# Two rows of the experts' result combined, turned and weighted later, behind the low parts of the first query weights

**Profile.** The page is one execution under the profiler, slowest core; times in us unless marked ns, Lnnn a source line. Parts: engine busy times, 40 slices in busy tenths (PEclk is TensorE's granted clock), DMA queues, the critical chain, the costliest instruction groups (busy, mean ns, idle before and its releaser), DMA issues.

```text
span 1565.4 us, 20051 instructions
## 1 busy us (share of the span) xinstructions
PE 1528.0 (98%) x7806; PEld 1237.8 (79%) x7806; DVE 1060.8 (68%) x1709; ACT 854.2 (55%) x1455; POOL 267.8 (17%) x337
## 2 busy tenths in 40 slices
PE   9999999999999999999999999999999999999998
PEld 8877777788877888888877766888878988888786
DVE  4267977865469999899887687574666333343895
ACT  5278776544555888888854434334544333332652
POOL 1000014531244100000073111111201000122320
PEclk9999999999999999999999999999999999999999
DMA  6122122114547999999943111031122232322995
GB/s 232 66 81 75 61 64 72 55 55 151 215 162 217 358 422 420 422 421 423 342 172 108 54 55 54 28 108 54 59 77 81 81 108 81 108 91 62 282 255 165
DMA packets 84929, 250.30 MB, mean 160 GB/s; under 512 B 7616, under 2 KB 10080, under 8 KB 72544
## 3 DMA queue, kind: packets, MB, share of 16 engines
q1 hardware_dynamic: 71520, 216.27, 38.4%
q0 software_dynamic: 6688, 17.85, 4.2%
q10 hardware_dynamic: 6624, 14.88, 2.5%
HBM read 236.39 MB, written 12.60 MB: 159 GB/s over the span
## 4 chain that ended last, share of the span: by engine, by line
PE 78%; DVE 12%; DMA 5%; ACT 3%; issue 1%; POOL 0%; SPq 0%; DVEq 0%; POOLq 0%; ACTq 0%
PE bank L113 71%; PE bank L122 4%; PE bank L116 4%; DMA slot<-in_w_down 3%; DVE low L144 2%; DVE REST L134 1%; DVE REST L144 1%; DVE REST L147 1%; DMA slot<-in_w_exp_down 1%; ACT REST L125 1%; DVE low L134 1%; DVE AL L134 1%; ACT CHH L128 1%; DVE REST L156 1%; DVE REST L153 1%
## 5 line engine op out<-in xcount | busy, mean ns | idle before, releaser
L134 DVE TENSOR_TENSOR low<-slot,CHH 128x1024 fp32r<-128x1024 f32 (+2 forms) x283 | 314.2, 1151 | 61.6 <-ACT CHH L128 60.5
L128 ACT ACTIVATE CHH<-slot 128x1024 fp32r<-128x1024 f32 (+2 forms) x283 | 271.7, 994 | 107.6 <-PE bank L113 31.4
L144 DVE SCALAR_TENSOR_TENSOR low<-slot,smalls,CHH 128x512 fp32r<-128x512 f32 (+1 forms) x232 | 178.4, 798 | 204.8 <-ACT CHH L128 204.6
L128 ACT ACTIVATE CHH<-slot,smalls 128x512 fp32r<-128x512 f32 (+1 forms) x232 | 156.1, 702 | 172.8 <-PE bank L113 84.1
L113 PE MATMUL bank<-AH,CHH 128*128 128x512 f32 (+1 forms) x640 | 248.5, 388 | 0.2 <-DVE AL L134 0.2
L113 PE MATMUL bank<-AL,CHH 128*128 128x512 f32 (+1 forms) x640 | 242.8, 379 | 0.0
L113 PE MATMUL bank<-AH,low 128*128 128x512 f32 (+1 forms) x640 | 242.6, 379 | 0.0
L113 PE MATMUL bank<-CHH,AH 128*128 128x512 f32 x512 | 215.6, 421 | 3.8 <-DVE low L144 2.8
L113 PE MATMUL bank<-low,AH 128*128 128x512 f32 x512 | 200.9, 392 | 0.0
L113 PE MATMUL bank<-CHH,AL 128*128 128x512 f32 x512 | 200.4, 391 | 0.0
L113 PE MATMUL bank<-CHH,XTF 128*128 128x512 f32 x512 | 161.2, 396 | 1.9 <-DVE REST L131 1.1
(11 more groups left out here) (196 smaller groups left out, 2462.6 us busy)
## 6 DMA issues: line engine op xcount, KB each, us to landing
slot<-in_w_in SPq DMA_DIRECT2D x35, 1024.0 KB, 5.2
slot<-in_w_exp_gate SPq DMA_DIRECT2D x32, 1024.0 KB, 14.1
slot<-in_w_exp_up SPq DMA_DIRECT2D x32, 1024.0 KB, 14.2
slot<-in_w_exp_down SPq DMA_DIRECT2D x32, 1024.0 KB, 14.6
slot<-in_w_gate SPq DMA_DIRECT2D x10, 1024.0 KB, 5.1
slot<-in_w_up SPq DMA_DIRECT2D x10, 1024.0 KB, 5.1
slot<-in_w_down SPq DMA_DIRECT2D x12, 768.0 KB, 5.9
slot<-in_w_out SPq DMA_DIRECT2D x8, 1024.0 KB, 6.0
```

The lines of the kernel that those rows point to most:

```text
L128: return self.e.activation(out, in_, ACT.Copy, scale=scale) if self.e else Issued()
L134: return self.e.tensor_tensor(out, a, b, op) if self.e else Issued()
L144: return self.e.scalar_tensor_tensor(out=out, in0=a, scalar=s, in1=b, op0=op0, op1=op1) if self.e else Issued()
```

**Old kernel.**

- three runs: 1565.96, 1570.69, 1568.18 us (median 1568.18)
- the profiled execution: 1567.22 us, its span 1565.4 us
- busy share of the span: PE 98%, VectorE 68%, ScalarE 55%, POOL 17%
- granted clock of PE, mean: 0.997

**Task.**

```python
def first_block(...):
    ...
        x = x + hier_moe(rmsnorm(x, ln2_g[l]), ...)      # two experts per token, weighted
    return rmsnorm(x, final_g)

def second_block(x, ...):
        h = rms_norm(x, norm_mix[l])
        proj = h @ w_in[l]
        rq, rk, rv, rg, dq, dk, dv = jnp.split(proj, split_at, axis=-1)
        ...
        dq = rms_norm(dq, diff_q_gain[l])                # per head of 64
```

**Modification.** Three tables of step numbers are changed in their last two entries (rows 2 and 3), the third in all four. Combining row 2 goes from step 31 to 35 and of row 3 from 37 to 42; turning them from 38 and 44 to 42 and 50; the gains from 31, 36, 44, 50 to 37, 44, 51, 57 (two ahead of `GAINED`). The tables are read by all four engines' programs. No instruction is added, taken away or altered.

```diff
-COMBINE = 18, 24, 31, 37
-TAIL = 24, 30, 38, 44
-GAINED = 33, 38, 46, 52
+COMBINE = 18, 24, 35, 42
+TAIL = 24, 30, 42, 50
+GAINED = 39, 46, 53, 59
```

**Predicted.** TensorE, busy for 98% of the span, was taken as the bound. New waits outweighed the closed gap, making the turn of dq row 2 10.5 us late: 1568.2 + 10.5 = 1578.7 us, range 1571 to 1584.

**After the run.** The kernel now needs 0.76% more time.

The changed kernel takes 1578.83 us in the median of 6 runs (1577.45 to 1582.11). The kernel before took 1567.55 beside it (6 runs, 1565.96 to 1572.1). The ratio is 1.0076, with an interval of 1.0059 to 1.0092: slower by 11.3 us. The profiled execution of the changed kernel has a span of 1575.6 us.

A forecast was written before the change was run, and what follows sets the result against it.

The forecast's parts named there:

- The gap closes: At PE's step 38, chunk 5's low part comes in time and the wait goes: gain 4.1 us.
- The price of one statistic: VectorE stands still between a row's gain and its dq copy: 2.9 us, of which POOL's five operations take 1.6.
- The first new wait: Near step 49, PE waits 2.3 us for the low half of row 2, and the clock falls again.
- The second and third: Turns of dq rows 0 and 1 on PE, held by late statistics: 5.0 and 8.1 us later than before.
- The fourth: Turn of dq row 2 on PE, held by the late copy of dq row 3: 10.5 us later than before.
- No more is added: Behind the turn of dq row 2, statistics are ready and VectorE has idle time, so the loss stays at 10.5 us.
- (1): Rival: the gap at chunk 5 closes and nothing takes its place, 1564.5 us; chance 0.05.
- (2): Rival: only the wait for row 2's low half reaches PE, no change, 1568.2 us; chance 0.07.
- (3): Rival: half of the 10.5 us delay is given back in the differential attention behind, 1573.5 us; chance 0.12.

The follow-up runs named there:

- e3: Changed kernel with the copies of dq and dk scaled by a constant column instead of the row's statistic: 1568.70 us, 1.0014 of the kernel before.
- e4: Changed kernel with four more one-column POOL operations in each row's statistic: 1581.37 us, 1.0101 of the kernel before.
- e5: Changed kernel with ScalarE's squares of the dq rows three steps later, behind the high halves: 1576.78 us, 1.0060 of the kernel before.
- e8: e6 with the gain of row 3 two steps earlier, ahead of the copy of dq row 2: 1566.44 us, 1.0000 of the kernel before.
- e1: Changed kernel with the gains back at their old steps, combining and turning still late: 1567.48 us, 1.0006 of the kernel before.
- e6: Changed kernel with gains of rows 0 to 2 sooner on VectorE, rows 2 and 3 turned later, row 3 combined later: 1567.65 us, 1.0007 of before.
- e7: e6 with row 2 turned at step 42 and ScalarE's squares of dq three steps later: 1570.05 us, 1.0024 of the kernel before.
- e2: Kernel before with the gains alone moved to their new steps: 1571.52 us, 1.0036 of the kernel before.

**Why the prediction was right, and where it was not.**

The forecast was 1578.7 us, the median 1578.83. Two small errors meet there: the kernel before ran at 1567.55 in the runs beside it, 0.6 below the figure that I added to, and the loss was 11.3 to 11.5 us, not 10.5. That they cancel to 0.1 us is luck.

**The gap closes: right.** The first matmul of step 38 starts at 803.94 with no idle listed, 0.34 us after the one ahead of it. The wait of 0.4 before the turn of row 2 didn't show as such: the transposes at 807.79 start 0.53 us after the last matmul, 0.30 more than at full pace, and no idle is listed.

**The price of one statistic: right.** 3.00 us of standstill for 2.9, and POOL's 1.64 for 1.6. e3 and e4 show that it is this chain that counts: without the wait most of the loss goes, and 1.1 us more of it per row return in full for rows 0 to 2.

**The first new wait: right in place and size** (2.25 for 2.3 us), with 1.2 GHz behind it. e5 shows the part of ScalarE's order in it.

**The second and third: right.** Turns of dq rows 0 and 1 5.19 and 8.59 us late, forecast 5.0 and 8.1. PE's waits there are 4.43 (4.6) and 1.63. POOL's scale of eight columns takes 1.10 from 818.29 to 819.39, ending with the gain that VectorE works on from 818.12 to 819.34; beside a copy out of PSUM at 846.19 it takes 0.20. So the price that I took from the earlier trace rows holds beside a gain. The Trainium skill, "SBUF — State Buffer", section "Who interferes with whom", says that a VectorE instruction with two inputs in SBUF contends with a GpSimd instruction that reads SBUF; the trace agrees, with 1.10 us beside the gain's two inputs in SBUF and 0.20 beside the copy out of PSUM.

**The fourth: right, and by the path that was named.** The turn of dq row 2 is 10.97 us late (10.5). The prediction had the first high part of the next weights behind ScalarE's squares of row 3, and the copy of dq row 3 behind five low parts at 838.8, with its statistic there at about the same time. The copy starts at 841.37, which is 839.1 in the times of the kernel before (less the 2.26 us from ahead of the stage), 0.3 later than forecast. VectorE waits 1.24 us for that high part ahead of the low part at 837.39, PE 0.29 and 0.36 for low parts. The two ends that it held for about equal are not: the statistic is ready 1.2 us before the copy, which waits for nobody, so the queue of low parts decides. e8 shows the same place in the spread order: with that gain earlier, the turn of dq row 2 comes 1.7 us sooner.

**"No more is added": wrong, by 0.48 us.** The turn of dq row 3 is 11.45 late. The step of the prediction that failed here is the overlap behind the fourth turn: VectorE's idle time was to keep everything behind it in time. But VectorE waits 0.71 us for a high part again ahead of the low part at 843.42, and PE's matmul at 844.23 comes 0.3 us late by it, in a gap too short for the list of waits; most of the rest is that the matmuls just behind the turn and behind that gap start further apart. That nothing behind gives the loss back held: +11.45 stands unchanged at the table loads up to 1110 us.

**The rivals.** (1) fell twice. The waits took the gap's place, and its premise doesn't hold either: in none of e1, e3, e6, e7 and e8, in which no combining stands between the low parts and the clock is 1.00 through the stage, did the stage get 4.1 us shorter. The best, e8, kept 0.9. Part of the rest went into smaller waits, 3.89 us in five in e1, 1.72 in three in e8; what is left of the 4.1 in e8, about 1.5, stands in no listed wait. The Trainium skill, "Perfetto Trace Analysis", section "Optimization Strategy", advises to find the gaps of the most contended engine and make what they wait for start sooner; the trace agrees that this gap waited for the low part and went when it came sooner, but the time by that rule, 1564.5, was 14 us off, since the same edit made four later dependencies start later. (2) would have been 1568.2: the second and third waits came. (3): no half was given back.

**What to carry to other kernels.**

A gap is worth its length only if the instructions pushed out of it don't become the head of another chain, so follow each to its last consumer before moving it. Here that was VectorE gain, ScalarE squares, five POOL operations, VectorE copy: 3 us, and with producer and consumer side by side in one in-order queue, that queue stands still as long. Moves that share such a queue are tried together, since two that cost 1.5 and 4.2 us alone cost 11.45 here.

**What the runs showed of the hardware.**

TensorE's clock after a wait of about 1.85 us is not settled by the wait alone. Far behind the change both kernels have the same six matmuls with the same wait. Before:

```profile
1147.72 2.17 PE L113 MATMUL bank<-PT,VM 128*128 128x512 f32 x6 [1.85 <-DVE REST L134]
```

and in the changed kernel:

```profile
1161.44 1.66 PE L113 MATMUL bank<-PT,VM 128*128 128x512 f32 x6 [1.84 <-DVE REST L134]
```

Before, the clock went to 1.2 GHz behind it (0.50 from 1150 to 1152 us); after, it stayed at 2.4. Over the 35 us around it the granted clock is 0.95 before (1125 to 1160 us) and 1.00 after, and 0.05 x 35 = 1.75 us is, by estimate, what came back between 1110 and 1220 us in this pair of profiles.

The other eight kernels have the same wait of 1.84 us in this place. Behind it the six matmuls took 1.65 to 1.67 us in e1, e2, e4 and e7, at a granted clock of 1.00 over the 5 us there, and 1.85 to 2.87 us in e3, e5, e6 and e8, at 0.66 to 0.69. So the clock fell in five of ten profiles, those of the kernel before, e3, e5, e6 and e8, and where it fell the stretch between the two table loads around it takes 118.4 to 118.6 us instead of 116.8 to 117.0. The split does not follow the edits: e3 and e5 differ from the changed kernel by one edit each and fell, e1 and e4 likewise and did not. What decides stays open, also whether one kernel does both in different executions, as each was profiled once.
